# Gate rows through device memory, and another order of the first loads, in a two-layer hybrid trunk on one core

## What was changed

- **Order of the first loads.** main (0, 0) goes behind mod item 7 instead of ahead of mod 6. On DVE `lo(0)` goes behind `mod_vectors(0, 0)`.
- **x turned one block later.** PE turns x behind mod block 3 instead of 2.
- **Taps of layer 0.** Their load goes from ACT's queue to SP's, behind the late constants (ahead of main (0, 3)), into `yc` instead of `prod`, as two DMAs of 30 rows and 1 row. PE turns them at step t = 10 (block cb0) instead of behind mod block 3; `taps_in` follows there. POOL no longer waits for them in layer 0. Layer 1 keeps one DMA of 31 rows.
- **Gates over device memory.** `g_rows`, `g_copy` and `G_AT` go. SP stores the two rows of a gate from `modrow` to a tensor in device memory (`store_gate`, 2 x 2 KB) and loads them from there onto 128 partitions (`spread_gate`, 128 x 1024 f32). For g1 the store is issued ahead of mod item (l, 2, 4) and the load ahead of (l, 2, 6); for g2 of layer 0 ahead of (1, 0, 4) and (1, 0, 6); for g2 of layer 1 behind the main items fo0 and fo1.
- **Bias.** The next bias is loaded ahead of item k = 6 instead of k = 4, without the wait on `g_tr`.

The diff, cut to its core:

```diff
-    items.insert(DK - 2, ("main", 0, 0))
+    items.append(("main", 0, 0))
...
-        taps = prod[0:TAPS, 1:3, :].rearrange("p a b -> p (a b)")
+        taps = [t[0:TAPS, a:a + 2, :].rearrange("p a b -> p (a b)") for t, a in ((yc, 2), (prod, 1))]
...
+        gate_row = nc.dram_tensor("gate_row", (2 * DEPTH, D), F32, kind="Internal").ap()
+        def spread_gate(eng, l, ng):
+            eng.wait_ge(s_ready, 2 * l + 2)
+            eng.wait_ge(ys_lo, l + 1)
+            eng.wait_ge(g_row, 16 * (2 * l + ng))
+            eng.dma_start(g1 if ng == 1 else g2, gate_row[2 * l + ng - 1].rearrange("(o n) -> o n", o=1).to_broadcast([P, D])).then_inc(g_ready, 16)
+        def store_gate(eng, l, ng):
+            eng.wait_ge(mod_row, 3 * l + ng + 1)
+            r = 64 * (ng - 1)
+            eng.dma_start(gate_row[2 * l + ng - 1].rearrange("(q n) -> q n", q=2), modrow[r:r + 64:32, :]).then_inc(g_row, 16)
...
-            eng.dma_start(taps, A["conv_dw_w"][l]).then_inc(s_taps[l], 16)
+            for r in ((slice(0, TAPS - 1), slice(TAPS - 1, TAPS)) if l == 0 else (slice(0, TAPS),)):
+                eng.dma_start(taps[l][r, :], A["conv_dw_w"][l][r, :]).then_inc(s_taps[l], 16)
...
                 if item == ("main", 0, 3):
                     late_constants(sp)
+                    load_taps(sp, 0)
...
-                    if k == 4 and (l, ng) != (0, 0):
+                    if k in (4, 6) and ng == 2:
+                        (store_gate, spread_gate)[k // 6](sp, l, 1)
+                    if k in (4, 6) and l and ng == 0:
+                        (store_gate, spread_gate)[k // 6](sp, l - 1, 2)
+                    if k == 6 and (l, ng) != (0, 0):
                         sp.wait_ge(mod_tr, 3 * l + ng)
-                        if ng != 1:
-                            sp.wait_ge(g_tr, 4 * l + (2 if ng == 2 else 0))
                         load_bias(sp, l, ng)
...
+                if l == 0 and t == TAP_COLUMNS_AT:
+                    tap_columns(0)
...
-                if t in G_AT:
-                    g_rows(l, *G_AT[t])
...
-                if k == 2:
+                if k == 3:
                     pe.wait_ge(ones_ready, 1)
...
-                if k == 3:
-                    tap_columns(0)
...
-                if t in G_AT:
-                    g_copy(l, *G_AT[t])
...
-            load_taps(act, 0)
...
-            taps_in(0)
             b_factor(0)
-            lo(0)
             mod_bias(0)
             mod_vectors(0, 0)
+            lo(0)
             norm(0, "su", 0, scale1, M_SH1)
```

More of the change, by code:

```diff
@@ L148 @@
 ATT_SPLIT_AT = 2 * AT[("ga", 0)] + 1
+TAP_COLUMNS_AT = 10
 UC_PAD_AT = 11
@@ L160 @@
 MIX_TURN_AT = {2 * AT[("cp", 1)] + 1: (0, 1), 2 * AT[("wo", 0)]: (2,), 2 * AT[("wo", 0)] + 1: (3,)}
-G_AT = {2 * (i + 2 + half) + 1: (m[0], half) for i, m in MOD_AT[0].items() if m[1] == DK - 1 for half in range(2)}
 PREP_AT = AT[("fg", 1)]
@@ L372, in trunk @@
             sem(n) for n in "ldt_spread vec_tr vec_cp c_tr silu_c c_ready".split())
-        row_zero, s_bias, mod_row, mod_tr, mod_ready, scale_ready, g_tr, g_ready = (
-            sem(n) for n in "row_zero bias_landed mod_row mod_tr mod_ready scale_ready g_tr g_ready".split())
+        g_row, row_zero, s_bias, mod_row, mod_tr, mod_ready, scale_ready, g_ready = (
+            sem(n) for n in "g_row row_zero bias_landed mod_row mod_tr mod_ready scale_ready g_ready".split())
         sq_ready, rb_ready, rms_ready, diag_ready, xt_ready, rinv_spread, rinv_copied, h_full, hhi_ready, hlo_ready = (
@@ L529, in _ @@
                         load_b(sp, 1)
+                    if item[1:] == (DEPTH - 1, AT[("fo", 0)]):
+                        store_gate(sp, DEPTH - 1, 2)
+                    if item[1:] == (DEPTH - 1, AT[("fo", 1)]):
+                        spread_gate(sp, DEPTH - 1, 2)
                     if item[1:] == (DEPTH - 1, AT[("fg", 0)]):
@@ L592, in mod_columns @@
                 last.then_inc(mod_tr, 1)
[L594 to L602, removed]
             def turn_part(n, t, half):
@@ L621, in spread_rinv @@
                 if n % 2:
-                    pe.wait_ge(g_ready, 4 * (n // 2) + 4)
+                    pe.wait_ge(v_ready, n // 2 + 1)
                 mm(rinv_bank(n)[:, t * P:(t + 1) * P], ones[:, :], rinv[:, t * P:(t + 1) * P], start=True, stop=True,
@@ L690, in v_transposes @@
             def v_transposes(l):
+                if l == 0:
+                    pe.wait_ge(tap_cp, 1)
                 for c, t0 in enumerate((0, CHUNK, P)):
@@ L878, in tap_columns @@
             def tap_columns(l):
-                pe.wait_ge(s_taps[l], 16)
+                pe.wait_ge(s_taps[l], 16 if l else 32)
                 if l == 0:
@@ L883, in tap_columns @@
                 for c in range(CT):
-                    last = nc.tensor.transpose(b_y[:, 256 + c * 32:256 + c * 32 + TAPS], taps[:, c * P:(c + 1) * P], ident[0:TAPS, 0:TAPS])
+                    last = nc.tensor.transpose(b_y[:, 256 + c * 32:256 + c * 32 + TAPS], taps[l][:, c * P:(c + 1) * P], ident[0:TAPS, 0:TAPS])
                 last.then_inc(tap_tr, 1)
             def side(l, t):
+                if l == 0 and t == TAP_COLUMNS_AT:
+                    tap_columns(0)
                 if t == ROPE_Q_AT:
@@ L988, in _ @@
                 pool.wait_ge(vec_tr, l + 1)
-                pool.wait_ge(tap_tr, l + 1)
+                if l:
+                    pool.wait_ge(tap_tr, l + 1)
                 nc.gpsimd.memset(prod[:, :, :], 0.0).then_inc(ct_zero, 1)
@@ L1063, in mix_hi @@
                 fn(hhi[:, 4 * n:4 * n + 4, t * P:(t + 1) * P], (b_s, b_t)[g % 2][:, :].rearrange("p (k q) -> p k q", k=4), ACT.Copy).then_inc(hhi_ready, 1)
[L1065 to L1071, removed]
             def prep(l):
@@ L1728, in post @@
                 elif kind == "fo" and n == NF - 1:
-                    dve.wait_ge(g_ready, 4 * l + 4)
+                    dve.wait_ge(g_ready, 16 * (2 * l + 2))
                     for t in range(TILES):
@@ L1772, in side @@
             def side(l, t):
+                if l == 0 and t == TAP_COLUMNS_AT:
+                    taps_in(0)
                 if t == ROPE_Q_AT:
```

3 lines of the change are left out of this document (1 added, 2 removed).

## What the kernel has to compute

```python
c_act = jax.nn.silu(c)
for l in range(DEPTH):
    mod = (c_act @ w_mod[l] + b_mod[l])[:, None, :]
    sh1, sc1, g1, sh2, sc2, g2 = jnp.split(mod, 6, axis=-1)
    h = rmsnorm(x, norm1_g[l]) * (1.0 + sc1) + sh1
    proj = h @ w_in[l]
    ...
    x = x + g1 * (mixed @ w_out[l])
    h2 = rmsnorm(x, norm2_g[l]) * (1.0 + sc2) + sh2
    ...
    x = x + g2 * ((jax.nn.silu(f_gate) * f_up) @ w_ffn_out[l])
return rmsnorm(x, final_norm_g)
```

## Where the time went without the edit

| | us |
|---|---|
| median of 3 runs (1011.04 to 1012.79) | 1011.47 |
| the profiled execution, its own time | 1011.44 |
| its span in the trace | 1009.6 |
| PE busy | 940.2 (93%) |
| DVE busy | 669.6 (66%) |
| ACT busy | 467.2 (46%) |

### Profiler output for the unedited kernel

One profiled execution on the slowest core, in us unless ns is written; L12 is line 12 of the kernel. 1 busy time (PEld: TensorE's weight loads), 2 busy tenths in 40 slices (PEclk: granted clock), 3 DMA queues, 4 the chain that ended last, 5 costly groups with the idle time before them and its releaser, 6 DMA issues.

```text
span 1009.6 us, 16086 instructions
## 1 busy us (share of the span) xinstructions
PE 940.2 (93%) x6839; PEld 785.6 (78%) x6839; DVE 669.6 (66%) x913; ACT 467.2 (46%) x548; POOL 9.3 (1%) x11
## 2 busy tenths in 40 slices
PE   5688999989999999999997998999999999999995
PEld 2587886656766979889996997766676699999994
DVE  3773978999577584465456676899966655454545
ACT  4485135723745564545345333573364454343432
POOL 2000000000000000000000000000000000000000
PEclk9798999999999999999998999999999999999998
DMA  9955235548777456555758335453967545555621
GB/s 345 239 204 210 85 126 208 209 138 292 259 250 194 172 181 208 208 209 209 243 175 181 112 126 209 169 211 122 290 214 279 197 142 192 177 199 172 203 85 42
DMA packets 128023, 194.01 MB, mean 192 GB/s; under 512 B 30706, under 2 KB 90618, under 8 KB 121808
## 3 DMA queue, kind: packets, MB, share of 16 engines
q1 hardware_dynamic: 127608, 192.85, 56.8%
q10 hardware_dynamic: 344, 0.14, 0.1%
HBM read 191.93 MB, written 1.05 MB: 191 GB/s over the span
## 4 chain that ended last, share of the span: by engine, by line
PE 60%; DVE 24%; DMA 6%; ACT 5%; issue 3%; ACTq 1%; DVEq 0%
PE bank L547 17%; PE bank L548 16%; PE bank L549 16%; DVE wlo L1368 8%; DVE yc L1651 7%; DMA raw<-in_w_in 2%; PE bank L583 2%; PE bank L648 2%; DMA prod<-in_conv_dw_w 2%; ACT whi L1023 2%; PE bank L804 2%; PE bank L671 1%; DMA raw<-in_w_out 1%; PE bank L659 1%; DMA raw<-in_w_mod 1%
## 5 line engine op out<-in xcount | busy, mean ns | idle before, releaser
L1368 DVE TENSOR_TENSOR wlo<-raw,whi 128x2048 fp32r<-128x2048 f32 (+1 forms) x135 | 302.8, 2243 | 230.7 <-PE bank L549 173.6
L1023 ACT ACTIVATE whi<-raw 128x2048 fp32r<-128x2048 f32 x132 | 252.3, 1912 | 164.0 <-DMA raw<-in_w_in 77.3
L547 PE MATMUL bank<-hhi,whi 128*128 128x256 f32 x928 | 267.0, 288 | 2.6 <-DVE wlo L1368 2.6
L548 PE MATMUL bank<-hlo,whi 128*128 128x256 f32 x928 | 263.8, 284 | 0.0
L549 PE MATMUL bank<-hhi,wlo 128*128 128x256 f32 x928 | 263.6, 284 | 0.0
L547 PEld LDWEIGHTS bank<-hhi,whi 128*128 128x128 f32 x928 | 179.2, 193 | 10.6 <-issue 5.9
L548 PEld LDWEIGHTS bank<-hlo,whi 128*128 128x128 f32 x928 | 179.3, 193 | 0.6
L549 PEld LDWEIGHTS bank<-hhi,wlo 128*128 128x128 f32 x928 | 179.2, 193 | 0.0
L547 PE MATMUL bank<-whi,bhi 128*128 128x512 f32 x304 | 121.4, 399 | 2.1 <-DVE wlo L1368 2.1
L548 PE MATMUL bank<-wlo,bhi 128*128 128x512 f32 x304 | 118.7, 391 | 0.0
L549 PE MATMUL bank<-whi,blo 128*128 128x512 f32 x304 | 118.5, 390 | 0.0
(11 more groups left out here) (256 smaller groups left out, 909.6 us busy)
## 6 DMA issues: line engine op xcount, KB each, us to landing
raw<-in_w_mod SPq DMA_DIRECT2D x48, 1024.0 KB, 7.2
raw<-in_w_ffn_in SPq DMA_DIRECT2D x44, 1024.0 KB, 5.1
raw<-in_w_in SPq DMA_DIRECT2D x38, 1024.0 KB, 5.3
raw<-in_w_ffn_out SPq DMA_DIRECT2D x22, 1024.0 KB, 5.0
raw<-in_w_out SPq DMA_DIRECT2D x8, 1024.0 KB, 6.0
raw<-in_w_in SPq DMA_DIRECT2D x16, 256.0 KB, 4.8
raw<-in_ssm_glu_b SPq DMA_DIRECT2D x4, 1024.0 KB, 5.1
raw<-in_ssm_glu_a SPq DMA_DIRECT2D x4, 1024.0 KB, 5.2
```

The source lines that it names most:

```text
L547: mm(o, w_hi, a_hi, start=start, stop=False, skip_group_check=True)
L548: mm(o, w_hi, a_lo, start=False, stop=False, skip_group_check=True)
L1023: fn(whi[mi % N_HI][:, :], raw[SLOT[item]][:, :], ACT.Copy).then_inc(s_hi, 1)
L1368: part = V.tensor_tensor(wlo[mi % N_LO][:, n], raw[SLOT[("main", *divmod(mi, NB))]][:, n], whi[mi % N_HI][:, n].bitcast(F32), ALU.subtract)
```

## On the chip

Change in run time: -0.62%.

| | before | after |
|---|---|---|
| median | 1011.98 us (20 runs, 1009.52 to 1017.64) | 1005.83 us (20 runs, 999.27 to 1011.59) |
| the profiled execution, its own time | 1011.44 us | 1004.95 us |
| its span in the trace | 1009.6 us | 1003.1 us |

The ratio of the times is 0.9938, with a 95% interval of 0.9923 to 0.9953. The forecast was 1005.2 us.

The account below looks back on a forecast made before the run. By the chain of waits PE bound 60% of the span and DVE 24%. 1011.44 - 2.4 (start) - 3.9 (g2 rows) + 0.1 (taps) = 1005.2 us, at 59%; range 1002.5 to 1008.5.

Parts of the forecast that it names:

- The start: First 38 us: main (0, 0) lands sooner, so h begins at 35.2 instead of 37.63, a gain of 2.4 us.
- The lag: First weight loads: the taps DMA, taken to share one engine with them, delays their completion by 2.1 us.
- Main (0, 2): Start: the load late next; if it stays at 44.73, it bounds the start's gain at 2.1 us.
- The new order: First loads: if they keep their old pace, reordering alone brings h to 37.24, a gain of 0.4 us.
- The late taps: Block cb0: four transposes now on PE, mostly hidden by its idle time; cost put at 0.1 us, 0.4 without cover.
- g1 rows: Convolution: products and copies leave a stage where DVE is the bound, so the gain is 0.
- g2 rows: Blocks wo2 and wo3: PE loses two gate rows of 1.24 us each; gain 1.97 us a layer, 3.9 for both.
- Stores and loads of the gates: SP's gate stores and 512 KB loads: waits met long before, weights behind not due yet; cost 0.
- the case without cover: Gate loads: 1.3 us of bytes and about 1 us of issue each, 9 us for the four.
- That memory is the bound: Rival, start: the taps hold nothing, only the new order's 0.4 us is left; 1007.1 us, 15%.
- That the gate's load goes through few engines: Rival: the 512 KB hold an engine for 17 us and weight loads behind it; 1022 us, 7%.
- That the gate rows were not the bound: Rival, wo2 and wo3: ACT's weight block or DVE's chain takes PE's gain back; 1009.0 us, 9%.

Follow-up runs that it names:

- taps_early: The changed kernel with layer 0's taps early on ACT's queue again as one DMA of 31 rows, still turned at step 10; ratio 0.9967 to the kernel before.
- split_act: The kernel before with layer 0's taps in the same place but as two DMAs of 30 rows and 1 row; ratio 0.9996.
- turn_at_2: The changed kernel with x turned behind mod block 2 again; run once and read from its trace, h began at 34.83 us.
- split_29_2: The kernel before with layer 0's taps in place as two DMAs of 29 and 2 rows; run once, h 25.02 us after mod block 1.
- after_again: The changed kernel run again with no edit, giving its second profile; ratio 0.9920 to the kernel before.
- front_only: The kernel before with all edits of the start (load order, x's turn, late taps), gate rows as they were; ratio 0.9974.
- both: The changed kernel with g1's gate load issued behind gc3's load and layer 1's taps also as 30 + 1 rows; 999.42 us, ratio 0.9896.
- both_again: The same kernel as both, run once more for its time; ratio 0.9928 to the kernel before.

## Looking back

### Why the prediction was right, and where it was not

**The start, 2.4 forecast, 2.97 measured in the first profile and 2.85 in the second.** The mechanism was as told: a taps DMA that shares one engine with the weights, loads that complete late while bytes move at full rate, then the weights' path through whi and wlo to h. The term was mis-sized in one place. The lag was taken as 2.1 us, from the pace of other loads, with bounds of 1.9 and 2.4; it is 2.6 to 2.7, outside them. Main (0, 0) was put at 30.9 and came at 30.45; 30.45 + 1.91 + 0.10 + 2.20 = 34.66, and h began at 34.67. The rows at hand would have given more: 62 KB at a sixteenth of the 401 GB/s of the earlier trace rows are 2.5 us, as an estimate. Main (0, 2) did not become the bound; it was rounded 1.8 us sooner, at 42.91.

**The new order, 0.4 forecast without the lag.** taps_early shows it: h at 37.60, 0.03 sooner than before. Its main (0, 0) came at 33.38, 0.35 later than the 33.03 that the 0.4 rests on. Counted from block 1, the new order is worth 0.1 to 0.2 us, with the lag (24.91 against 25.02 and 25.13) and without it (22.21 against split_act's 22.31). The rest of split_act's 35.25 against 34.67 is the start of block 1 itself, 12.94 against 12.46. turn_at_2 (22.19) shows x's turn to be nothing. So nearly all of the start's gain is the lag's.

**The late taps, +0.1.** The four transposes are hidden: PE begins the state-space input at 86.83, 3.02 us before its 89.85 of the earlier trace rows, a little more than lo(1) gained.

**g1 rows, 0.** Right: DVE is the bound of the convolution in both kernels.

**g2 rows, 1.97 per layer.** Right: 1.92 and 2.00, and 1.99 and 2.05 with the gates alone. The reading that PE's 1.24 us give only 0.73 at the second tile, because DVE with ACT's root becomes the bound, is what the rows of wo3 show: 4.00 us between the tiles became 3.22, a gain of 0.78, and the tile starts right behind rinv.

**Stores and loads of the gates, 0.** Wrong: +0.72 and +0.45 us in the first profile, +0.21 and +0.54 in the second. The step that failed is "mod 6 of that group is not due on PE for blocks yet". The prediction named the mod item and the main item that wait behind the gate's load, but asked only of the mod item when it is due. The main item is cp1's, for which ACT already waited 4.16 us in the kernel before, so that it had no cover. The price given for the case without cover, 1.3 us of bytes, is near what the wait grew by, 1.38 to 2.23 us; ACT's next waits, for w_out, were then shorter (3.31 instead of 5.03 us at the second one in layer 0), which gave back more than half.

**The rivals.** That memory is the bound fell with split_act and split_29_2. The 358 GB/s of the Trainium skill, DMA: Bandwidth & Descriptors, section "Where 436 GB/s comes from", are exceeded by the 415 GB/s above, and the measurement decides. That the gate's load goes through few engines fell with its 7.0 us to landing, where 17 us were put for it. That the gate rows were not the bound fell at wo3.

**The sum.** The terms of the change make -5.72 in the first profile where -6.2 was forecast: 0.6 more at the start, 0.1 for the taps that were hidden, 1.2 less at cp1. The remaining -0.73 are steps of 0.5 to 3 us that partly cancel. -1.50 near 330 us is the clock's: the kernel before was granted 0.66 on the mean from 324 to 329 us. +3.06 is the clock's, as after_again shows. -1.64 behind 716 us is a load of w_in that took 8.68 us in the kernel before; split_act and split_29_2, with the gates as they were, gain it too (1.65 and 1.48), and front_only, with a load of 8.72 us there, does not; why the load took so long is open. That the forecast met the median within 0.6 us is luck: two of its terms were off by 0.6 and 1.2 us in opposite directions, and two profiles of the same code end 6.45 and 9.34 us ahead of the kernel before.

### What to carry to other kernels

Count the rows of a small DMA: with 31 or 29 of them here its bytes acted as if on one engine, and the large loads in flight completed later by about those bytes at a sixteenth of the rate. Choose the cut by the rows that are left: 30 + 1 took the lag away, 29 + 2 left it. Or issue such a DMA where the loads behind it have room, as the late taps did. A load that is needed late still stands in the queue ahead of the next weights: look at the second item behind it as well as the first, and issue it where the items behind it are not waited for. Read the gain of an edit from the same instruction in two traces, stretch by stretch, and repeat the profile of one kernel before a step outside the edit is put down to it.

### What the runs showed of the hardware that was not expected

**The clock, with one and the same code.** Over the 20 runs of the changed kernel the mean granted clock went from 0.963, at 1007.68 and 1008.73 us, to 0.974, at 999.27 us; the slowest run, 1011.59 us, had 0.967. Stretches at the lower level came and went in places where PE ran the same products behind the same wait: PE had idled 1.72 us for wlo at 357.78 and took 0.41 us a product by 358.88; in the second profile it had idled 1.71 us at 357.89 and stayed at 0.28. From 335 to 358 us both profiles show the full clock and PE busy for 20.6 us, so that nothing there tells the two apart. The times of this one kernel spread over 12 us, more than either part of the change is worth; how much of that is the clock's is not shown.

PE in the first profile of the changed kernel, then in the second:

```profile
357.78 0.39 PE L568 MATMUL bank<-hhi,whi 128*128 128x256 f32 x1 [1.72 <-DVE wlo L1368]
...
358.88 0.41 PE L569 MATMUL bank<-hlo,whi 128*128 128x256 f32 x1
```

```profile
357.89 0.38 PE L568 MATMUL bank<-hhi,whi 128*128 128x256 f32 x1 [1.71 <-DVE wlo L1368]
...
358.83 0.28 PE L569 MATMUL bank<-hlo,whi 128*128 128x256 f32 x1
```

**The load of ssm_glu_b in layer 0.** Issued right behind a mod block, it took 5.18 us to landing in the kernel before, and in other profiles up to 7.64 (both; 7.12 in both_again, 6.52 in split_act, 5.2 and 5.85 in the two profiles of the changed kernel). What follows on DVE waits for it, so 0.3 to 2.6 us of what a kernel had gained by then are given back here. The bias load that the change moved to this place is not its cause, since split_act, without it, has 6.52. What is the cause stays open.

**The rate of a single stream.** The first loads of the changed kernel move 415 GB/s between 10 and 28 us, and 402 in the kernel before with its lag, but split_act, without the lag, moves 402 too: the bytes do not tell that a part of each load is late.
